# A RetNet and HGRN2 layer on eight cores: another order for the first stage and for the output blocks

**Profile.** One profiled execution on the slowest core, in us unless ns is written; L12 is line 12 of the kernel. 1 busy time (PEld: TensorE's weight loads), 2 busy tenths in 40 slices (PEclk: granted clock), 3 DMA queues, 4 the chain that ended last, 5 costly groups with the idle time before them and its releaser, 6 DMA issues.

```text
span 901.2 us, 13631 instructions; the slowest of 8 cores (892.3 to 901.2 us)
## 1 busy us (share of the span) xinstructions
PE 828.2 (92%) x5361; PEld 755.2 (84%) x5361; DVE 562.7 (62%) x924; ACT 387.8 (43%) x640; POOL 159.8 (18%) x183
## 2 busy tenths in 40 slices
PE   1568898997999999999999999999999999999993
PEld 1567787896889998899988999999999788878772
DVE  4957878744844674424643256454737758874898
ACT  2633234249324641236322363224435646543762
POOL 0000000000420150000500015062501532320241
PEclk9867889799999999999999999999999999999998
DMA  8979999626543443443333433445348275552893
GB/s 256 307 229 289 279 274 281 198 59 190 162 127 118 141 131 104 130 135 112 112 99 111 135 107 115 120 128 158 113 124 252 92 210 155 167 147 63 242 314 142
DMA packets 129135, 149.27 MB, mean 166 GB/s; under 512 B 7960, under 2 KB 106608, under 8 KB 127664
## 3 DMA queue, kind: packets, MB, share of 16 engines
q1 hardware_dynamic: 128128, 146.99, 54.5%
q0 software_dynamic: 224, 1.31, 0.5%
q10 hardware_dynamic: 720, 0.10, 0.1%
HBM read 147.33 MB, written 1.05 MB: 165 GB/s over the span
## 4 chain that ended last, share of the span: by engine, by line
PE 70%; DMA 11%; DVE 10%; ACT 3%; DVEq 2%; SPq 2%; issue 1%; ACTq 1%
PE main L706 47%; PE own L706 12%; DMA ada_in<-w_ada 8%; PE sc L706 7%; PE aux L706 3%; DVE ada_sum L1548 2%; SPq L595 2%; DMA w_raw<-w_in 2%; DVE stats L1554 1%; DMA x_in<-x 1%; DVE w_low L1579 1%; DVEq L1551 1%; ACT w_high L1130 1%; DMA w_raw<-w_out 1%; PE sc L948 1%
## 5 line engine op out<-in xcount | busy, mean ns | idle before, releaser
L1579 DVE TENSOR_TENSOR w_low<-w_raw,w_high 128x512 fp32r<-128x512 f32 x237 | 173.3, 763 | 154.1 <-ACT w_high L1130 153.4
L1130 ACT ACTIVATE w_high<-w_raw 128x512 fp32r<-128x512 f32 x242 | 148.1, 628 | 242.5 <-DMA w_raw<-w_in 239.1
L706 PE MATMUL main<-w_high,h_hi 128*128 128x256 f32 x640 | 182.7, 285 | 0.3 <-DVE w_low L1579 0.3
L706 PE MATMUL main<-w_high,h_lo 128*128 128x256 f32 x640 | 181.1, 283 | 0.0
L706 PE MATMUL main<-w_low,h_hi 128*128 128x256 f32 x640 | 181.1, 283 | 0.0
L706 PEld LDWEIGHTS main<-w_high,h_hi 128*128 128x128 f32 x640 | 122.8, 192 | 0.6 <-DVE w_low L1579 0.6
L706 PEld LDWEIGHTS main<-w_low,h_hi 128*128 128x128 f32 x640 | 122.8, 192 | 0.0
L706 PEld LDWEIGHTS main<-w_high,h_lo 128*128 128x128 f32 x640 | 122.7, 192 | 0.0
L706 PE MATMUL main<-h_hi,w_high 128*128 128x512 f32 x256 | 107.1, 418 | 1.9 <-DVE w_low L1579 1.9
L706 PE MATMUL main<-h_lo,w_high 128*128 128x512 f32 x256 | 104.4, 408 | 0.0
L706 PE MATMUL main<-h_hi,w_low 128*128 128x512 f32 x256 | 104.1, 407 | 0.0
(11 more groups left out here) (333 smaller groups left out, 1638.5 us busy)
## 6 DMA issues: line engine op xcount, KB each, us to landing
w_raw<-w_in SPq DMA_DIRECT2D x224, 256.0 KB, 3.6
ada_in<-w_ada SPq DMA_DIRECT2D x64, 512.0 KB, 9.5
w_raw<-w_ada SPq DMA_DIRECT2D x64, 256.0 KB, 3.0
ew_raw<-w_out SPq DMA_DIRECT2D x33, 256.0 KB, 8.1
x_in<-x SPq DMA_DIRECT2D x8, 1024.0 KB, 19.0
x_raw<-x SPq DMA_DIRECT2D x16, 448.0 KB, 4.0
w_raw<-w_out SPq DMA_DIRECT2D x18, 256.0 KB, 8.8
kx_raw<-w_out SPq DMA_DIRECT2D x6, 256.0 KB, 9.3
```

The costliest lines, as they stand in the source:

```text
L706: return nc.tensor.matmul(*a, skip_group_check=True, **k)
L1130: fn(high_of(step), raw_of(step), ACT.Copy).then_inc(w_hi_ready, 1)
L1579: tt(low_of(step), raw_of(step), high_of(step).bitcast(F32), ALU.subtract).then_inc(w_lo_ready["dve"], 1)
```

**Old kernel.**

- time before, median of 2: 910.83 us (904.71 to 916.95)
- profiled execution, its own time: 903.03 us
- its span, slowest core: 901.2 us (all cores: 892.3 to 901.2)
- PE busy: 828.2 us, 92%
- DVE busy: 562.7 us, 62%
- ACT busy: 387.8 us, 43%
- moved by DMA: 149.27 MB, mean 166 GB/s
- chain that ended last: PE 70%, DMA 11%, DVE 10%, ACT 3%

**Reference program.**

```python
def reference(x, c, positions, w_ada, b_ada, w_in, lb_logits, hg_norm_w, w_out, ln_w, ln_b):
    ...
        mod = cond @ w_ada[l] + b_ada[l]                 # cond = silu(c), w_ada 2048 x 6144
        shift, scale, gate = jnp.split(mod, 3, axis=-1)
        h = (_layernorm_noaffine(x) * (1.0 + scale[:, None]) + shift[:, None]).astype(x.dtype)
        proj = h @ w_in[l]                               # 2048 x 7168
        rq, rk, rv, rg, hq, hf, hi, hg = jnp.split(proj, SPLIT_POINTS, axis=-1)
        ...
        mixed = jnp.concatenate([ret, hgo], axis=-1).astype(x.dtype)
        y = mixed @ w_out[l]                             # 2048 x 2048
        z = ALPHA * x + gate[:, None] * y
        x = (_layernorm_noaffine(z) * ln_w[l] + ln_b[l]).astype(x.dtype)
```

**Change tried.** In the first stage, step 0 runs after the first group of sums and half of the products of the second; the sums of group kp+1 stand between the first two and the last two banks of the value step of kp; `all_step` of unit 0 has k outermost and waits for one slice of `h` at a time. VectorE makes the low parts of `h` one slice at a time between the chunks. The output blocks go in another order, with two residuals after the last weight splits and two behind the loop. ScalarE makes the gate diagonals. The exponentials of the first forget gates, and two logarithms and an exponential behind them, stand at other steps on ScalarE.

```diff
@@ -123,13 +123,14 @@
 
 GATE_SUM_AT = {at: gates[-1] // NK for at, gates in GATE_AT.items() if gates[-1] % NK == NK - 1}
 K_ORDER = list(range(NK // 2, NK)) + list(range(NK // 2))
-OUT_ORDER = [(K_ORDER[0], nb) for nb in (2, 3, 0, 1)] + [(k, nb) for k in K_ORDER[1:-4] for nb in range(4)] + [(k, nb) for nb in range(4) for k in K_ORDER[-4:]]
+OUT_ORDER = ([(k, nb) for first in (2, 0) for k in K_ORDER[:NK // 2] for nb in (first, first + 1)]
+             + [(k, nb) for k in K_ORDER[NK // 2:] for nb in (0, 1)] + [(k, nb) for nb in (2, 3) for k in K_ORDER[NK // 2:]])
 RING_NO = {step: i for i, step in enumerate(RING_STEPS)}
 OUT_FIRST = len(RING_STEPS)
 assert OUT_FIRST % RING == 0
 OUT_SLOTS = list(range(RING, RING + E_SLOTS)) + list(range(RING)) + list(range(RING + E_SLOTS, OUT_RING))
 OUT_LEAD = E_SLOTS
-Z_AFTER = [len(OUT_ORDER) - 9 + 4 * nb for nb in range(3)]
+Z_AFTER = [len(OUT_ORDER) - 3, len(OUT_ORDER) - 1]
 
 AT_STEP = [(u, n) for u, (kind, _, _, _) in enumerate(UNIT) for n in range(NK if kind == "g" else STEPS)]
 START_SPLITS = 2 * STEPS + 6
@@ -748,10 +749,11 @@
             if t == SMALLS_AFTER:
                 pe.wait_ge(smalls_in, 64)
                 nc.tensor.transpose(sc0[:, 0:P], smalls[:], ident[:]).then_inc(smalls_turned, 1)
-        for j in range(2):
-            for part in range(4):
-                mod_product(4 * j + part)
-            mod_sums(j)
+        for part in range(4):
+            mod_product(part)
+        mod_sums(0)
+        for part in range(2):
+            mod_product(4 + part)
 
         h_part = (h_hi, h_lo)
         w_part = (w_high, w_low)
@@ -762,25 +764,25 @@
             step = ("all", u, kp)
             slot, _ = ring_slot(step)
             wait_lo(pe, step)
-            if u == 0 and kp == STEPS - 1:
-                for k in (NK - 2, NK - 1):
+            if u == 0:
+                if kp == 0:
+                    pe.wait_ge(x_placed, 4 * NT)
+                for k in (2 * kp, 2 * kp + 1):
                     pe.wait_ge(h_ready, k + 1)
                     for b in range(4):
                         at = (k % 2) * W + b // 2 * P
                         for i, (wp, hp) in enumerate(PARTS):
                             last = mm(main[:, b, :], w_part[wp][:, slot, at:at + P],
                                       h_part[hp][:, k, b % 2 * 512:(b % 2 + 1) * 512],
-                                      start=False, stop=(k == NK - 1 and i == 2))
+                                      start=(k == 0 and i == 0), stop=(k == NK - 1 and i == 2))
                         if k == NK - 1:
                             last.then_inc(bank_done[b], 1)
+                if kp < STEPS - 1:
+                    last.then_inc(w_used, 1)
                 return
-            if u == 0:
-                pe.wait_ge(h_ready, 2 * kp + 2)
             for b in range(4):
-                if kp == 0 and u:
+                if kp == 0:
                     pe.wait_ge(bank_read[b], ALL_NO[u] - 1)
-                elif kp == 0 and b == 0:
-                    pe.wait_ge(x_placed, 4 * NT)
                 for kk in range(2):
                     k = 2 * kp + kk
                     if UNIT[u][0] == "hf":
@@ -801,16 +803,17 @@
                 elif b == 3:
                     last.then_inc(w_used, 1)
 
-        def early_step(kp):
+        def early_step(kp, banks):
 
             step = ("early", 0, kp)
             slot, _ = ring_slot(step)
             wait_lo(pe, step)
-            for b, bank in enumerate((own, sc0, sc1, aux)):
+            for b in banks:
+                bank = (own, sc0, sc1, aux)[b]
                 if b == 0 and kp == 0:
                     pe.wait_ge(smalls_placed, 1)
                 elif b == 3:
-                    pe.wait_ge(mod_ready, kp + 2 if kp < STEPS - 2 else NK // 2)
+                    pe.wait_ge(mod_ready, min(kp + 2, NK // 2))
                 for ti in range(2 if b < 3 else 1):
                     t = 2 * b + ti
                     for kk in range(2):
@@ -1017,7 +1020,24 @@
             for job, i in SIDE_JOBS.get((u, n), ()):
                 side(job, i)
 
+        all_step(0, 0)
+        mod_product(6)
+        early_step(0, (0,))
+        mod_product(7)
+        early_step(0, (1,))
+        mod_sums(1)
+        early_step(0, (2, 3))
+        for kp in range(1, STEPS - 1):
+            all_step(0, kp)
+            early_step(kp, (0, 1))
+            mod_sums(kp + 1)
+            early_step(kp, (2, 3))
+        all_step(0, STEPS - 1)
+        early_step(STEPS - 1, (0, 1, 2, 3))
+
         for u, (kind, i, all_col, own_col) in enumerate(UNIT):
+            if u == 0:
+                continue
             if kind == "g":
                 for k in range(NK + 1):
                     if k < NK:
@@ -1046,17 +1066,10 @@
             for kp in range(STEPS):
                 if all_col is not None:
                     all_step(u, kp)
-                if u == 0 and kp == STEPS - 2:
-                    mod_sums(NK // 2 - 1)
-                    early_step(kp)
-                elif u == 0:
-                    early_step(kp)
                 if own_col is not None:
                     own_step("own", u, kp)
                 if u in ALSO:
                     own_step("also", u, kp)
-                if u == 0 and kp < STEPS - 3:
-                    mod_sums(kp + 2)
                 beside(u, kp)
 
 
@@ -1380,16 +1393,14 @@
             kind, i = UNIT[u][:2]
             if kind == "hq":
                 if n == 0:
-                    forget_exps(0, UNIT_NO["hf", 0], (0, 1))
-                elif n in (1, 2):
-                    forget_exps(0, UNIT_NO["hf", 0], (n + 1,))
-                elif n == 4:
+                    forget_exps(0, UNIT_NO["hf", 0])
+                elif n == 6:
                     act.drain()
                     fn(g_s[:], g_s[:], ACT.Ln, bias=one_t)
+            elif kind == "hv":
+                if n == 2:
+                    fn(g_k[:], g_k[:], ACT.Ln, bias=one_t)
                 elif n == 6:
-                    fn(g_k[:], g_k[:], ACT.Ln, bias=one_t)
-            elif kind == "hv":
-                if n == 1:
                     act.drain()
                     fn(g_s[:], g_s[:], ACT.Exp, scale=-1.0)
             elif (kind, i) == ("hf", 1):
@@ -1447,8 +1458,21 @@
                     ret_copy_qk(1)
                 if 0 <= n - RET_GATE_AT < RET_HEADS:
                     ret_sigmoid(n - RET_GATE_AT)
+                if 0 <= n - GATE_ROWS_AT + 1 < 4:
+                    gate_diagonal(n - GATE_ROWS_AT + 1)
                 if 0 <= n - MIX_SPLIT_AT < MIX_HG:
                     mixed_hi(n - MIX_SPLIT_AT)
+
+        def gate_diagonal(nb):
+
+            if nb:
+                wait_filled(act, "gate_rows", nb - 1)
+            else:
+                wait_emptied(act, "gate_sum", 3)
+                wait_filled(act, "ret_sums", 1)
+            for k in range(4):
+                last = fn(gate_diag[:, k * P:(k + 1) * P], ident[:], ACT.Copy, scale=gate_t[:, 4 * nb + k:4 * nb + k + 1])
+            last.then_inc(diag_ready, 1)
 
         def mixed_hi(m):
             wait_emptied(act, "mix", m)
@@ -1591,23 +1615,22 @@
             stt(out=scale1_t[:, js], in0=sums[:, 2:4], scalar=1.0, in1=ada_bias[:, 16 + 2 * j:18 + 2 * j],
                 op0=ALU.add, op1=ALU.add).then_inc(mod_ready, 1)
 
-        def low_h(j):
-            for k in (2 * j, 2 * j + 1):
-                dve.wait_ge(h_made, k + 1)
-                tt(h_lo[:, k, :], lnx_t[:, k, :], h_hi[:, k, :].bitcast(F32), ALU.subtract).then_inc(h_ready, 1)
+        def low_h(k):
+            dve.wait_ge(h_made, k + 1)
+            tt(h_lo[:, k, :], lnx_t[:, k, :], h_hi[:, k, :].bitcast(F32), ALU.subtract).then_inc(h_ready, 1)
 
         for j in range(1, NK // 2):
-            for i in range(4 * j, 4 * j + 4):
-                ada_add(i)
-                sooner = j >= NK // 2 - 2
-                if i == 4 * j + (0 if sooner else 1):
-                    mod_columns(j - 1)
-                if i == 4 * j + (2 if sooner else 3):
-                    low_h(j - 1)
-                    split_lo(RING_STEPS[2 * j - 2:2 * j])
+            ada_add(4 * j)
+            mod_columns(j - 1)
+            for part in (1, 2):
+                ada_add(4 * j + part)
+                split_lo(RING_STEPS[2 * j - 3 + part:2 * j - 2 + part])
+                low_h(2 * j - 3 + part)
+            ada_add(4 * j + 3)
         mod_columns(NK // 2 - 1)
         split_lo(RING_STEPS[NK - 2:NK])
-        low_h(NK // 2 - 1)
+        low_h(NK - 2)
+        low_h(NK - 1)
         split_lo(RING_STEPS[NK:START_SPLITS])
 
         ts(minus_mean, x_mean, -1.0, None, ALU.mult)
@@ -1914,10 +1937,6 @@
             elif kind == "g":
                 if 0 <= n - GATE_ROWS_AT < 4:
                     copy_gate_rows(n - GATE_ROWS_AT)
-                if n == GATE_ROWS_AT - 2:
-                    gate_diagonal(0)
-                if 0 < n - GATE_ROWS_AT + 1 < 4:
-                    gate_diagonal(n - GATE_ROWS_AT + 1)
```

(8 more changed lines are left out.)

**Effect.** New time over old: 0.9971, so close to no change.

The changed kernel takes 904.21 us (median of 44 runs), the kernel before 906.27 us (median of 42). The ratio is 0.9971 with a 95% interval of 0.996 to 0.9982: 0.29% faster, about 2.6 us (906.27 x 0.0029). Runs in which one die ran at a lower clock than the other are left out of this ratio and all others here. The forecast was 899 us, 11.8 us less than the 910.83 us known then. That was the median of two early runs (904.71 and 916.95 us), and it lay 4.6 us above the median of the 42.

What follows compares the result with a forecast made beforehand. The prediction took the stream of modulation weights, then TensorE's steps left at its end, to bound the kernel where the change acts first. Terms 8 - 2 + 2 + 1 = 9 us; forecast 899 us from 910.83, range 889 to 911 us.

Steps and rivals of the forecast that it cites:

- 8 us from the first stage: End of the first stage: the last step starts near 181 us in place of 188.94, 8 us less, and later work follows.
- 2 us for new waits there: First stage: products 6 and 7 and all sums stand behind matmuls, VectorE waits for those sums; 2 us taken off.
- 2 us from the output projection: Output projection: two residuals leave the way of the last weight splits, the third fits under the last eight blocks; about 2 us.
- 1 us from the gate diagonals: Gate diagonals, 3.01 us for four on VectorE, go to ScalarE: 1 us less.
- TensorE's lateness: End of the first stage: TensorE has steps left when the stream ends; the new order runs it about one step ahead.
- the three steps that the forecast counted behind the stream's end: First stage: steps starting at 163.31, 176.66 and 188.94 us, still to be done then; the third's last matmul ends at 199.44 us.
- the other side: First stage: VectorE waits about 3 us in each of seven groups, stream loses 21 us, kernel about 922 us; no separate chance.

**Why the prediction was wrong.**

The forecast was added up to about 9 us, and 2.6 us came. Its sum was 8 us from the first stage, less 2 us for new waits there, plus 2 us from the output projection and 1 us from the gate diagonals. The 899 us put forward are 11.8 us below 910.83, 2.8 us more than that sum, and no term stands for them.

**The main cause: the forecast left out the chain between the last weights and the last step of the first stage.** It took TensorE's lateness for all that held this step, and had it start near 181 us instead of 188.94. But the step reads `h` made from the last group of weights. On that core, core 0 of the kernel before, the last addition ended at 177.3 us. Behind it stand the last sums on TensorE, then the columns and the two parts of `h`, and the first slice that the step reads was ready at 187.7 us. In none of the ten kernels traced did this chain take less than 6.0 us. So the step could start at 183.3 us at the soonest, 5.6 us sooner and not 8, and only if the sums waited for nothing.

TensorE did have a backlog, but one of 3.0 us. Of the three steps that the forecast counted behind the stream's end, the first was over, on that core, when the last weights were added. In the kernel before it began the step ahead of the last 3.0 us after that step's `h` was ready (mean; 0.7 to 5.5 us on the eight cores). The last sums stood behind that step's 24 matmuls, and ended 6.4 us after the last addition. The change took the backlog away, but put value matmuls of two banks ahead of the last sums, and these still ended 5.2 us after the last addition. From there it takes 6.2 us to the last part of `h`, in both kernels. So the last step began 9.2 us behind the last addition in place of 11.4, 2.2 us sooner. Of these, 0.9 us were lost again: TensorE now waits 1.8 us for `h` ahead of the step, its clock then fell to 0.50 within the step on four of the eight cores, and there the step took 11.3 to 11.4 us up to its third value bank, in place of 9.7. The stage's end went from 195.7 to 194.4 us: 1.3 us, not 8.

With one edit, the last sums moved ahead of the value matmuls of the two banks, they ended 2.1 us after the last addition and the stage ended 3.1 us nearer to the stream's end. That shows that in the new order the place of the sums in TensorE's queue, and not its amount of work, sets this end. The kernel's time didn't show these 3 us: it took 901.76 us, and two kernels that kept the sums behind the two banks took 901.43 and 902.17 us on the same chip.

**The stream's end did not move, because a new wait took the place of the old one.** The last addition ended at 174.6 us before and after. Before, VectorE waited 25.3 us for the stream and 7.4 us for the sums on core 0; after, 12.7 and 18.2 us. The forecast gave the wait for the sums 2 us of the total, and named as the other side a loss of 21 us from it. The wait came as that rival said, 2.6 us a group, but it cost nothing, since VectorE would have waited for the weights otherwise. With 3.1 MB less to load, the kernel before had its last addition 9.9 us sooner and the kernel after only 0.9 us; with the sums ahead of the matmuls and the shorter stream it came 10.2 us sooner than in the kernel after. So the order before was paced by the stream, and the order after is paced by the sums as well, at nearly the same speed. (All sums sooner with the whole stream was not run; that it would be paced by the stream again is argued, not shown.) The term of 2 us was 0 here.

**The output projection gave nothing where a gain of 2 us was forecast.** It took 1.3 us longer in the two kernels' traces (53.5 and 54.8 us), but that is within its scatter: 52.9 to 55.4 us in the seven traced kernels with the new order of blocks, 53.5 to 54.2 us in the three with the old. What the traces show is that one wait took the place of another. The new order reads the last retention head at block 44 in place of 50, and its low part stands on VectorE behind weight splits that wait for their weights; TensorE waited 2.0 to 3.9 us for it, on every core (mean 2.9), and 1.9 us of waits for low parts of the weights went. The step that failed looked at residuals alone and not at which inputs the new order needs sooner. On the residuals it was half wrong too, as residual 0 still stands ahead of the split of block 62. With the old order of blocks and residuals put back the kernel took 898.15 us against 899.66 us on the same chip, so the new order is no gain, and perhaps a loss of 1 to 2 us. The Trainium skill says, in PSUM — Partial Sum Buffer, section "Engine vs sequencer instructions", that the queues of ScalarE, VectorE and GpSimdE are strictly first in, first out; the trace agrees, as the 0.42 us instruction starts only at 871.93 us, right behind two splits that had waited 3.39 and 0.60 us.

**The gate diagonals gave 2.0 us where 1 us was forecast.** That is the right mechanism with the size too small: from the end of the last forget-gate unit to the first output matmul it took 329.3 us before and 327.3 after, 327.0 to 327.5 us in the other seven kernels that had them on ScalarE, and 329.6 us in the other one that had them on VectorE. There TensorE waited 1.7 us for them, mean of eight cores, and on ScalarE not at all. No kernel was run with this part of the change alone.

**A term was missing.** The two units behind the first stage took 1.8 us less, and the next two 1.0 us more. In the first two TensorE's waits for low parts of the weights fell from 4.0 to 2.4 us, mean of eight cores. ScalarE's exponentials and logarithms have other places there, and in the kernel with only the first stage put back this stretch took 17.0 us, between the 17.6 us of before and the 15.8 us of after; but that run had the lower clock, and how the 1.8 us divide is not settled.

The direction was right; the size was off by more than a factor of three. The measured 904.21 us lies within the range given and near the 899 us, but that is in part luck: the kernel before took 906.27 us over many runs, and not the 910.83 us from which the forecast was counted.

**What to carry to other kernels.**

Before the lateness of an engine behind a stream is counted as a gain, add up the shortest chain from the stream's end to the input of the last step: the step can't start sooner than that, however early the engine is. What can be saved is what lies above that chain, and the cheapest place to look is a small reduction that stands behind large matmuls in the same queue. A wait that goes away is a gain only if no other wait fills the same gap; shorten the stream or the wait by itself in each version, and together, and see which moves the end. When the order of blocks changes, write down for each late input at which block it is needed before and after, and what stands ahead of its producer in that engine's queue.

**What the runs showed of the hardware.**

Besides full clock and 0.50 there is a third level, 0.81. It showed on one of the two chips of the experiments. The kernel after with its first stage put back ran there with all eight cores at 0.81 for part of the time: from 100 us on in six cores and from 149.5 us on in cores 0 and 1, with breaks, until 260 to 313 us. Its runs and those of the kernel before that are compared there all had cores at a mean clock of 0.925 to 0.937, and took 911.0 to 920.46 us. Three kernels with the new first stage took 896.93 to 902.99 us on the same chip, with every core at 0.964 or more. On the other chip the kernel before took 898.05 to 905.23 us in nearly all runs; one with two neighbouring cores at 0.936 and 0.937 took 910.9 us. At 0.81 the mean 128x512 matmul from 200 to 300 us on core 0 was 433 ns, and at 1.00 it was 390 ns. The level ended on core 0 at 313 us, with TensorE busy for 99.97 of 100 us from 300 us on. Why it came with the old first stage on that chip is not shown; that it isn't the order alone is seen in the kernel with all sums sooner and the shorter stream, most of whose runs had pairs of cores at 0.94 on the other chip. So the same change was worth 0.2% on one chip, and kernels that hold it were 1.5% ahead on another.

The Trainium skill has this level in TensorE: Matmul & The Clock Gate, section "Seeing it yourself": a limiter of the peak current takes a whole die to 13/16 of the clock, 1.95 GHz, once three of its cores run dense matmuls, and holds it while the load lasts. The level agrees (0.81). But in the runs here pairs of neighbouring cores had it at times of their own (cores 0 and 1 from 149.5 us, cores 2 and 3 from 100.3 us), and it went away while TensorE stayed full. In the traces of the other nine kernels, with the work spread over eight cores in the same way, no core had it. The measurements decide.

Of the half clock (0.50, 1.2 of 2.4 GHz) the kernel after has less: 53 us a core in place of 73 us, mean of eight cores over the whole kernel. In the kernel before it fell where the backlog arose. On core 0 it began at 158.8 us, after TensorE had stood waiting for sums from 156.6 us, and lasted to 169.0 us; the 24 matmuls of the step that began in it took 8.31 us, and those of the next step, at full clock, 5.47 us. The four cores with most of it between these sums and the step ahead of the last (9.3 to 9.5 us) were 3.1 to 5.5 us late with that step, and core 1, with the least, 0.7 us. That the clock made the backlog is read from these figures, and no run changed it alone. In the kernel after it fell in the last step on four cores, after a wait of 1.8 us, and the step took 1.6 to 1.7 us longer there.
